# A hybrid mixer layer: waits for weights at first use, second gate buffers, early copies on VectorE, output projection in two halves

### What does this kernel compute?

```python
h = rms_norm(x, norm_g[l])                       # x: (8, 4096, 1024) float32
proj = h @ w_in[l]
u_lru, q_gla, k_gla, v_gla, g_lr, q_xa, gate = jnp.split(proj, split_points, axis=-1)
# widths            1024  256  256  512  16  512  2048
u = causal_depthwise_conv(u_lru, conv_w[l], conv_b[l])      # width 4
y_lru = rg_lru(u, lru_w_a[l], lru_b_a[l], lru_w_i[l], lru_b_i[l], lru_lambda[l])
y_gla = gla(q_gla, k_gla, v_gla, g_lr, gla_w_g2[l], gla_b_g[l], gla_norm_g[l])
mem_n = rms_norm(mem, mem_norm_g[l])                        # 256 memory tokens
y_xa = memory_cross_attention(q_xa, mem_n, w_mem_kv[l])     # 4 heads
y = jnp.concatenate([y_lru, y_gla, y_xa], axis=-1) * jax.nn.silu(gate)
x = x + y @ w_out[l]
return rms_norm(x, final_norm_g)
```

### Which lines change?

- TensorE no longer waits for WAI and WG4 before its first transpose; `lg(0, 0)` and `lo(0)` wait for them. W2 has three semaphores in place of one.
- SGX is doubled and LM goes from two buffers to three. `dynamic_dma_scratch_size=8192` is given.
- For the first two tiles, one of two transposed copies (`hte`), the squares of tile 1, both squares of the memory tiles, one memory copy, both `mve` and the copies of v go from ScalarE to VectorE.
- `out` becomes `outa` (channels 0 to 7, recurrence) and `outb` (8 to 15), which share a bank and can have other work between them.
- The start, the loop and the end have new orders on all engines; the loop ends three iterations earlier, and what they did is written out.
- GpSimd and SyncE issue the weight and memory loads in another order.
- The last sub-tile is squared, normed and stored in two halves of 512 columns.

```diff
+NLM, NLA = 3, 3
-    nc = bass.Bass("TRN2", target_bir_lowering=False)
+    nc = bass.Bass("TRN2", target_bir_lowering=False, dynamic_dma_scratch_size=8192)
-        SGX = sb("SGX", [128, 8, T], BF16)
+        SGX = [sb("sgx%d" % i, [128, 8, T], BF16) for i in range(2)]
-        LM = sb("LM", [128, 2, 2, T])
+        LM = sb("LM", [128, NLM, 2, T])
...
             def lg(t, c):
                 b = begin(("lg", t, c), RA)
                 n = 8 * t + c
+                if n == 0:
+                    e.wait_ge(ld_wai, 16)
...
-            def out(t, j, nh):
+            def outa(t, j, nh):
                 b = begin(("out", t, j, nh), RA, (d_add, NSUB * t + j + 1) if nh else None)
-                for fc in range(16):
+                for fc in range(8):
                     if fc == 0:
                         e.wait_ge(y_lru, 8 * (t + 1))
-                        e.wait_ge(ld_w2, 16 * 3)
+                    if fc % 4 == 0:
+                        e.wait_ge(ld_w2[fc // 4], 16)
...
+            def outb(t, j, nh):
+                b, _ = slot["out", t, j, nh]
+                for fc in range(8, 16):
                     if fc == 8:
                         e.wait_ge(y_gla, NSUB * t + j + 1)
                         e.wait_ge(d_w2g, 2)
                     if fc == 12:
                         e.wait_ge(y_xa, NSUB * t + j + 1)
+                        e.wait_ge(ld_w2[2], 16)
...
             e.wait_ge(ld_cst, 16)
-            e.wait_ge(ld_wai, 16)
-            e.wait_ge(ld_wg, 16)
             e.wait_ge(p_init, 1)
             tr(0, 0)
             tr(0, 1)
             u(0, 0)
             u(0, 1)
+            lg(0, 0)
+            tr(1, 0)
+            lg(0, 1)
+            u(0, 2)
             glr(0)
+            u(0, 3)
             lo(0)
...
+            outa(15, 0, 0)
+            outa(15, 0, 1)
+            outa(15, 1, 0)
+            o(15, 1)
+            outa(15, 1, 1)
+            ones(15, 1)
+            outb(15, 0, 0)
+            pvm(15, 1)
+            outb(15, 0, 1)
+            outb(15, 1, 0)
+            outb(15, 1, 1)
...
             def silu(t, p):
                 b, _ = slot["g", t, p]
                 e.wait_ge(*filled("g", t, p))
-                if p < 4 and t >= 2:
+                if t >= 2:
                     e.wait_ge(*filled("out", t - 2, NSUB - 1, 1))
-                if p >= 4 and t >= 1:
-                    e.wait_ge(*filled("out", t - 1, NSUB - 1, 1))
```

The start of ScalarE's, VectorE's, GpSimd's and SyncE's lists:

```diff
             hte(0, 0)
-            sqa(1, 0)
-            hte(0, 1)
-            msq(0)
             tap0(0, 0)
-            msq(1)
+            tap0(0, 1)
+            th(0, 0)
+            hte(1, 0)
             glrc(0)
...
             xn(0, 0)
             xn(0, 1)
+            hte(0, 1)
+            sqa(1, 0)
+            msq(0)
             taps(0, 0, 1)
+            sqa(1, 1)
             xn(1, 0)
+            xn(1, 1)
...
-            e.wait_ge(*x_loaded("A", 0, 1))
+            e.wait_ge(*x_loaded("A", 0, 0))
             w1l(0)
-            e.dma_start(out=WAI[:, :, :, :].rearrange("p a c n -> p (a c n)"), in_=wai_d[:, :]).then_inc(ld_wai, 16)
             wgll()
+            w1l(2)
+            rs0(0)
+            wail()
+            rs0(1)
+            halo(1)
+            rsm(0)
             w1l(1)
...
             e.dma_start(out=WG4[:, :], in_=wg4_d[:, :]).then_inc(ld_wg, 16)
+            mxl(0)
             lxa(1, 1)
-            mxl(0)
             mgl()
```

More of the change, by code:

```diff
@@ L134, in build @@
         s_ht = [sem("s_ht%d" % i) for i in range(NSUB)]
-        ld_wgl, ld_w2, ld_w2g = sem("ld_wgl"), sem("ld_w2"), sem("ld_w2g")
+        ld_w2 = [sem("ld_w2_%d" % i) for i in range(3)]
+        ld_wgl, ld_w2g = sem("ld_wgl"), sem("ld_w2g")
         ld_x = [sem("ld_x%d" % i) for i in range(3)]
@@ L299, in lo @@
                 e.wait_ge(*released("glr", t))
+                if t == 0:
+                    e.wait_ge(ld_wg, 16)
                 for kc in range(2):
@@ L555, in pe_program @@
                 if 0 <= t - 1 < NT:
-                    ones(t - 1, 1)
+                    outb(t - 1, 0, 0)
                 if 0 <= t < NT:
                     u(t, 5)
-                    lg(t, 3)
+            lg(14, 3)
+            outa(13, 0, 1)
+            outb(13, 0, 1)
+            sc(14, 0, 0)
+            u(14, 6)
+            outa(13, 1, 0)
+            g(14, 4)
+            u(14, 7)
+            pvm(13, 1)
+            sc(14, 0, 1)
+            k(14)
+            outb(13, 1, 0)
@@ new lines, in pe_program @@
+            q(14)
+            g(14, 7)
+            lg(14, 4)
+            lg(14, 5)
+            outa(13, 1, 1)
+            kv(14)
+            lg(14, 6)
+            outb(13, 1, 1)
+            g(14, 2)
+            g(14, 5)
+            g(14, 3)
+            lg(14, 7)
+            g(14, 6)
+            att(14, 0)
+            u(15, 0)
+            att(14, 1)
+            sc(14, 1, 0)
+            sc(14, 1, 1)
+            pvm(14, 0)
+            glr(15)
+            u(15, 1)
+            xq(15, 0)
@@ new lines, in pe_program @@
+            o(14, 0)
+            v(15, 0)
+            u(15, 2)
+            lg(15, 0)
+            lo(15)
+            ones(14, 0)
+            g(15, 1)
+            v(15, 1)
+            g(15, 0)
+            o(14, 1)
+            lg(15, 1)
+            u(15, 3)
+            lg(15, 2)
+            xq(15, 1)
+            outa(14, 0, 0)
+            sc(15, 0, 0)
+            u(15, 4)
+            u(15, 5)
+            ones(14, 1)
+            outb(14, 0, 0)
+            k(15)
+            lg(15, 3)
@@ new lines, in pe_program @@
+            outa(14, 0, 1)
+            pvm(14, 1)
+            sc(15, 0, 1)
+            outb(14, 0, 1)
+            u(15, 6)
+            outa(14, 1, 0)
+            u(15, 7)
+            outb(14, 1, 0)
+            lg(15, 4)
+            lg(15, 5)
+            kv(15)
+            q(15)
+            outa(14, 1, 1)
+            outb(14, 1, 1)
+            g(15, 4)
+            g(15, 7)
+            g(15, 5)
+            lg(15, 6)
+            lg(15, 7)
+            g(15, 2)
+            sc(15, 1, 0)
@@ L561, in act_program @@
+            g(15, 6)
+            att(15, 0)
+            g(15, 3)
+            att(15, 1)
+            sc(15, 1, 1)
+            pvm(15, 0)
+            o(15, 0)
+            ones(15, 0)
+            outa(15, 0, 0)
[9 more added lines that the diff above has]
+            outb(15, 1, 1)
         def act_program(e):
@@ L787, in act_program @@
-            mve(1)
-            em(0, 2)
+            lnx(1)
+            em(0, 2)
+            el(0, 2)
+            mke(1)
+            tap0(1, 2)
+            xc(0, 0)
+            ex(0, 2)
+            silu(1, 1)
             th(0, 7)
-            el(0, 2)
             xc(0, 1)
-            tap0(1, 2)
             pe_(0, 0, 0)
-            ex(0, 2)
+            pe_(0, 0, 1)
             ea(0, 3)
+            silu(0, 2)
+            tap0(1, 3)
+            gsq(0, 0)
+            silu(0, 3)
+            silu(0, 5)
@@ L814, in act_program @@
             silu(0, 7)
-            xc(1, 0)
             silu(1, 0)
-            silu(0, 4)
-            th(1, 2)
-            gex(0, 0)
-            gsq(0, 1)
-            vc(1, 1)
             pe_(0, 1, 0)
             pe_(0, 1, 1)
-            xc(1, 1)
-            for t in range(T0, NT + 2):
+            gsq(0, 1)
+            xc(1, 0)
+            th(1, 2)
+            ea(1, 0)
+            gln(0, 1)
+            for t in range(T0, NT - 1):
+                if 0 <= t - 1 < NT:
+                    em(t - 1, 0)
@@ L905, in act_program @@
                     lnx(t)
+                    ea(t, 0)
+                if 0 <= t - 1 < NT:
+                    gln(t - 1, 1)
+                if 0 <= t < NT:
                     tap0(t, 5)
-        def dve_program(e):
+            gex(13, 1)
+            em(14, 0)
+            el(14, 0)
+            th(14, 3)
+            ea(14, 1)
+            tap0(14, 6)
+            ex(14, 0)
+            em(14, 1)
+            eqk(14)
+            el(14, 1)
+            sqo(13, 0)
+            pe_(14, 0, 0)
@@ new lines, in act_program @@
+            tap0(14, 7)
+            ex(14, 1)
+            pe_(14, 0, 1)
+            silu(14, 4)
+            th(14, 4)
+            silu(14, 7)
+            th(14, 5)
+            th(14, 6)
+            ea(14, 2)
+            em(14, 2)
+            silu(14, 2)
+            silu(14, 5)
+            sqo(13, 1)
+            th(14, 7)
+            silu(14, 3)
+            silu(14, 6)
+            el(14, 2)
+            tap0(15, 0)
+            glrc(15)
+            tap0(15, 1)
+            pe_(14, 1, 0)
@@ new lines, in act_program @@
+            ea(14, 3)
+            ex(14, 2)
+            gsq(14, 0)
+            em(14, 3)
+            pe_(14, 1, 1)
+            xc(15, 0)
+            vc(15, 0)
+            el(14, 3)
+            tap0(15, 2)
+            gln(14, 0)
+            ex(14, 3)
+            gex(14, 0)
+            enx(15)
+            th(15, 0)
+            silu(15, 1)
+            silu(15, 0)
```

(310 more changed lines are left out.)

600 lines of the change are left out of this document (310 added, 290 removed).

### What did one profiled run look like?

How to read it: one execution, slowest core, us unless ns; L and a number is a source line. 1 busy time by engine, 2 the same in 40 slices (tenths; PEclk the granted TensorE clock), 3 DMA queues, 4 the chain that set the end, 5 groups by cost and what they waited for, 6 DMA issues and landing times.

```text
span 977.4 us, 26485 instructions; the slowest of 8 cores (974.0 to 977.4 us)
## 1 busy us (share of the span) xinstructions
PE 879.7 (90%) x7104; PEld 629.7 (64%) x7104; DVE 694.9 (71%) x1320; ACT 825.8 (84%) x1603; POOL 431.3 (44%) x830
## 2 busy tenths in 40 slices
PE   0366678999999999999999999999999999999966
PEld 0245465777677676767776776767677767767642
DVE  1154345968687887879686878777787868787782
ACT  1376647999998999999999989999999999898971
POOL 2032232536445362535364453726363644445261
PEclk9978889999999999999999999999999999999988
DMA  9799944314233232414142332334151423413021
GB/s 198 164 155 180 182 73 117 109 53 115 66 93 88 82 91 59 119 39 102 53 114 67 93 88 83 99 56 115 39 117 37 115 66 93 88 40 87 29 76 55
DMA packets 89772, 90.25 MB, mean 92 GB/s; under 512 B 74144, under 2 KB 74528, under 8 KB 87584
## 3 DMA queue, kind: packets, MB, share of 16 engines
q1 hardware_dynamic: 87184, 73.06, 28.2%
q0 software_dynamic: 2448, 15.50, 9.9%
HBM read 69.44 MB, written 16.78 MB: 88 GB/s over the span
## 4 chain that ended last, share of the span: by engine, by line
PE 79%; issue 5%; DMA 5%; ACT 4%; DVE 4%; POOL 1%; DVEq 0%; SPq 0%; ACTq 0%; POOLq 0%
PE pb L247 31%; PE pb L375 20%; PE pb L234 12%; PE pb L263 5%; DMA MX<-mem 3%; PE pb L301 2%; DMA W2G<-w 2%; PE pb L360 1%; PE pb L241 1%; PE pb L349 1%; PE pb L242 1%; ACT LA L612 1%; PE pb L309 1%; PE pb L335 1%; PE pb L332 1%
## 5 line engine op out<-in xcount | busy, mean ns | idle before, releaser
L247 PE MATMUL pb<-ht,W 128*128 128x256 bf16 x3072 | 367.4, 275 | 8.2 <-DVE IU L959 2.8
L247 PEld LDWEIGHTS pb<-ht,W 128*128 128x128 bf16 x3072 | 300.4, 99 | 59.3 <-issue 15.0
L945 DVE SCALAR_TENSOR_TENSOR LU<-pb,PV,LU 128x256 f32<-128x256 f32 x384 | 171.0, 480 | 109.9 <-ACT LU L595 95.4
L234 PE MATMUL pb<-ht,W 128*128 128x259 bf16 x1024 | 138.7, 281 | 6.3 <-issue 2.7
L1269 POOL TENSOR_TENSOR LM<-LM,IU 128x256 f32<-128x256 f32 x128 | 92.8, 740 | 88.3 <-ACT LM L629 88.2
L375 PE MATMUL pb<-W,sgl 128*128 128x512 bf16 x512 | 122.6, 383 | 3.1 <-POOL sgl L1277 3.1
L375 PE MATMUL pb<-W,SGX 128*128 128x512 bf16 x512 | 122.1, 382 | 0.0
L234 PEld LDWEIGHTS pb<-ht,W 128*128 128x128 bf16 x1024 | 99.5, 100 | 34.9 <-issue 13.1
L967 DVE TENSOR_TENSOR_SCAN LM<-LA,HST,LM 128x256 f32<-128x256 f32 x128 | 94.3, 765 | 10.7 <-POOL LM L1269 10.1
L595 ACT ACTIVATE LU<-pb,PV 128x256 f32<-128x256 f32 x128 | 70.7, 557 | 31.3 <-PE pb L234 31.1
L1277 POOL TENSOR_TENSOR sgl<-sgl,LM 128x256 bf16<-128x256 bf16 x128 | 94.4, 738 | 0.0
(11 more groups left out here) (113 smaller groups left out, 1556.9 us busy)
## 6 DMA issues: line engine op xcount, KB each, us to landing
xl<-x SPq DMA_DIRECT2D x64, 512.0 KB, 5.4
out<-xl SPq DMA_DIRECT2D x32, 512.0 KB, 3.0
W<-w POOLq DMA_DIRECT2D x12, 1024.0 KB, 17.7
WKV<-wkv POOLq DMA_DIRECT2D x2, 1024.0 KB, 28.7
W2G<-w SPq DMA_DIRECT2D x2, 1024.0 KB, 15.0
MX<-mem SPq DMA_DIRECT2D x2, 512.0 KB, 19.7
NGB<-rows SPq DMA_DIRECT2D x1, 512.0 KB, 9.0
WAI<-wai POOLq DMA_DIRECT2D x1, 512.0 KB, 16.4
```

The costliest lines, as they stand in the source:

```text
L234: m = e.matmul(out=PB[b][:, 0:T + 3], lhsT=W1[:, P_L + c // 4, dc, (c % 4) * 128:(c % 4 + 1) * 128], rhs=HT[t % 2][:, dc, HALO - 3:HALO + ...
L247: m = e.matmul(out=PB[b][:, off + i * T:off + (i + 1) * T], lhsT=W1[:, piece, dc, (c0 + i) * 128:(c0 + i + 1) * 128], rhs=HT[t % 2][:, dc, ...
L945: m = e.scalar_tensor_tensor(out=LU[:, n % 4, :], in0=PB[b][:, kk:kk + T], scalar=pv(PV_CONVW + 4 * c + kk), in1=LU[:, n % 4, :], op0=ALU. ...
```

### How fast was the old version?

| | before |
|---|---|
| time, median of 3 runs | 979.69 us (979.67 to 980.62) |
| profiled execution, its own time | 978.97 us |
| its span, slowest core | 977.4 us (cores 974.0 to 977.4) |
| TensorE (PE) busy | 879.7 us, 90% |
| ScalarE (ACT) busy | 825.8 us, 84% |
| VectorE (DVE) busy | 694.9 us, 71% |
| GpSimd (POOL) busy | 431.3 us, 44% |
| moved by DMA | 90.25 MB |

### What was expected?

The prediction took TensorE to bound the kernel between start and tail, with room at the ends. It summed 979.7 - 14 (start) - 6 (end) - 2 (loop) = 958 us, range 944 to 971.

### Did it help?

The kernel now needs 6.8% more time.

| | before | after |
|---|---|---|
| time, median | 979.68 us (978.96 to 980.62, 4 runs) | 1046.39 us (1043.44 to 1050.5, 4 runs) |
| ratio after to before, 95% interval | | 1.0683 (1.0645 to 1.0722) |
| profiled execution, its own time | 978.97 us | 1047.36 us |
| its span, slowest core | 977.4 us | 1045.8 us (cores 1028.1 to 1045.8) |
| TensorE busy | 879.7 us | 907.4 us, 87% |

The kernel became 6.8% slower.

What follows compares the result with a forecast made beforehand.

Steps and rivals of the forecast that it cites:

- the term for the loop: Loop, 180 to 900 us: new order and second gate buffers can win 7 us at most; 2 us counted, could be lost.
- the 99% of TensorE: From 180 to 900 us: TensorE busy 712.8 of 720 us at full granted clock, taken as leaving 7 us to win.
- The start: First 180 us, TensorE idle 72.6 us: 5 us off the WAI wait, 9 us off the GLR wait, 14 us in all.
- the 15.26 us of a W2G load: Start: VectorE said to stand 15.26 us behind a W2G load; nothing of it was counted as gain.
- The end: From 930 us on, TensorE idle 18.4 of 48 us: early gate products and a halved last tile give a third, 6 us.
- The way to the other side: Loop: banks held longer, ScalarE late 1.9 us in each of 16 tiles, 30 us against 20 won: 990 us; slower, chance 0.08.

### Why was the prediction wrong?

**Main cause.** The kernel became 67 us slower because the loop's new order made TensorE wait twice in each tile, and its clock fell behind 14 of the 24 waits of twelve tiles. Twelve tiles take 712.5 us where they took 643.8. Of the 68.8 us, 44.5 are idle time and 24.3 are longer busy time for the same products, at a mean granted clock of 0.97 where it had been 1.00. With the old order of the loop put back, and all new buffers kept, a tile took 53.52 us, against 53.65 before and 59.38 after.

**The step that failed** is the term for the loop: a gain of 2 us was put in the sum for its new order ("I count 2 us, and could as well lose them"), and the loop lost 68.8 us over twelve tiles. The step took the 99% of TensorE as a bound on what the new order could do. That number bounds only the gain. It says that the old order hid every other engine's latency behind TensorE's work; it does not say by how much. The new order gave that slack away in two places, each shown by a run:

- From root to bank. The root of the third pair of recurrence blocks comes on ScalarE behind the last SiLU and a table load. That was so before too, but then GpSimd did two gate products and their state copies ahead of its wait for the root, waited 2.69 us and needed 4.4 us for the recurrence products of the third and fourth pair. In the new order it waits 8.14 us and needs 9 us for them, as the gate products and copies now lie between them. Scans, gate product and the freeing of a bank follow, and TensorE waits 2.6 us a tile. With the root alone made early the kernel took 1013.2 us. With GpSimd's copies and gate products alone moved into its 8 us of waiting it took 1012.5 us. Either gives back half of the loss.
- From norm to keys. VectorE makes the decayed keys behind a final norm, and their transpose is issued behind a store and a load of 512 KB. It lands in 5.0 us. With keys and transpose alone put ahead of these it landed in 2.4 us, TensorE's wait of 1.3 us a tile went, and the kernel took 1034.1 us.
- With GpSimd's order and the early keys together the kernel took 997.0 us and a tile 55.08 us, so the two places are three quarters of the loop's loss. The last 1.4 us a tile were not isolated.

The Trainium skill, Perfetto Trace Analysis, Optimization Strategy, reads a gap that repeats on the engine that should be full as a possible lack of buffers or banks. Here it pointed at the right object, a bank, but more of them was not what was missing: the same eight banks were enough once their release came sooner.

**The start: 14 us forecast, 4.1 us measured.** The forecast took 5 us of TensorE's wait of 25.4 us for WAI ahead of its first transpose, and 9 us of its wait of 11.5 us for the copy of the low-rank product. TensorE's first transpose now starts at 13.9 us and not at 25.4, and TensorE no longer waits for that copy. But other waits took their place. The first recurrence product waits 11.1 us for WAI, and with the 13.9 us that makes 25.0. The longest of the new waits (us in total, times, longest us; kernel after, first 50 us, then up to 180 us):

```profile
PE pb L248 <- DMA WAI<-wai: 11.1, 1, 11.1
```

```profile
PE pb L239 <- DVE LU L1189: 10.8, 1, 10.8
PE pb L330 <- DMA KTM<-KD: 9.3, 2, 7.3
```

In the first 50 us the DMA engines are full (0.98), and from 50 to 125 us the kernel after does no more TensorE work than before (46.6 against 47.8 us). The first transpose of the keys took 21.52 us to land among the weights. The prediction had allowed for full DMA engines, but sized what that leaves by the waits it saw, and here waits that were removed while the loads went on came back as others. It also read the 15.26 us of a W2G load in the chain as time for which VectorE stands; VectorE waited 8.7 us for it. No term of the sum rests on that. The Trainium skill's first page, Trainium Kernel Development and Optimization, Key Constraints, says that transfers issued from different queues run on the same 16 engines and interleave. The trace agrees: the weights come from GpSimd's queue and the transpose, with its 21.52 us, from SyncE's.

**The end: 6 us forecast, about 3 us measured.** From tile 14 to the end the kernel takes 149.1 us, before 145.3, as this stretch begins within the loop's last pass: up to the low-rank product of tile 15 it takes 60.7 us where it took 53.6, a loss like that of the loop's other passes. From there to the end it takes 88.4 us, before 91.7, so the written-out end by itself won about 3 us; in the kernel with GpSimd's order and the early keys it takes 86.4 us. Halves of the last norm and store gave nothing behind the last product: 10.0 us remain there (1035.8 to 1045.8), before 8.4 (969.0 to 977.4).

**The way to the other side** had been named: banks held longer and ScalarE late, 1.9 us a tile, 990 us. Direction and object were right, as a bank that comes free late is the larger of the two waits. The transposed keys were not in it. The size was a third of the 5.7 us measured, and the chance of 0.08 was far too low for a change that reorders five engines in a stretch where TensorE had waited 6.4 us in twelve tiles.

### What carries over to other kernels?

A stretch in which the bounding engine is 99% busy has next to nothing to win by a new order (here 7 us in 720) and much to lose; ask how much slack each chain around it has, from last input to the freed bank, and forecast the loss by that. In an in-order engine, look at what stands behind an operation that is known to wait: work that fits into the wait belongs ahead of it. Put a small transfer that the bounding engine waits for ahead of large ones in its queue, and judge a start that is full of loads by the bytes, not by the waits that go.

### What did the runs show of the hardware?

A wait of about 2 us in an otherwise full stream can cost TensorE more than itself. In twelve tiles of the kernel after, the granted clock averaged 0.72 to 0.75 in the 6 us behind 14 waits of 1.7 to 2.7 us, and stayed at 1.00 behind three waits of 2.5 us and seven of 0.4 to 1.5 us. With keys and root both early, it stayed at 1.00 behind eleven waits of 1.6 to 1.7 us, and with GpSimd's order and the early keys behind all its waits of 0.6 us. So waits of the same length did and did not bring it down. In the loop the lower clock came with 24.3 us of the 68.8. The Trainium skill, TensorE: Matmul & The Clock Gate, What's actually happening, describes the throttled clock as the resting state that activity releases. In the loop the trace agrees: the clock came down only behind waits, and was back at 1.00 some 6 us after TensorE took up its work again.

The transpose of the keys, from on-chip to on-chip memory, landed in a median of 2.4 us when issued ahead of a 512 KB store and a 512 KB load in the same queue, in 5.0 us directly behind them, and in 21.52 us during the loading of the weights. In the kernel before, where it was issued behind the load and ahead of the store, it took 3.8 us.
